# First norm weights loaded as four rows and turned into columns by VectorE, in a two-layer decoder trunk on eight cores

**Trace summary.** The page is one execution under the profiler, slowest core; times in us unless marked ns, Lnnn a source line. Parts: engine busy times, 40 slices in busy tenths (PEclk is TensorE's granted clock), DMA queues, the critical chain, the costliest instruction groups (busy, mean ns, idle before and its releaser), DMA issues.

```text
span 481.7 us, 6678 instructions; the slowest of 8 cores (480.9 to 481.7 us)
## 1 busy us (share of the span) xinstructions
PE 472.9 (98%) x2488; PEld 400.4 (83%) x2488; DVE 337.2 (70%) x556; ACT 302.3 (63%) x485; POOL 56.2 (12%) x39
## 2 busy tenths in 40 slices
PE   7999999999999999999999999999999999999995
PEld 7787899888898888888898888888888787788984
DVE  2698899739645565679345464678776897787895
ACT  3796788734453545653527685866667966768773
POOL 0000000153920000097700000000000000000000
PEclk9999999999999999999999999999999999999998
DMA  7971244000310004000246553736837668545581
GB/s 189 273 249 46 94 173 172 0 1 0 131 45 1 0 1 175 1 0 1 98 165 221 178 209 135 252 110 202 272 126 236 228 233 267 198 148 179 180 284 57
DMA packets 21362, 66.64 MB, mean 138 GB/s; under 512 B 4051, under 2 KB 4435, under 8 KB 20947
## 3 DMA queue, kind: packets, MB, share of 16 engines
q1 hardware_dynamic: 21331, 66.23, 41.7%
HBM read 65.69 MB, written 0.52 MB: 137 GB/s over the span
## 4 chain that ended last, share of the span: by engine, by line
PE 96%; DMA 2%; DVE 1%; ACT 1%; SPq 0%; issue 0%; DVEq 0%; ACTq 0%
PE Z L453 18%; PE Z L455 17%; PE Z L454 17%; PE S L431 5%; PE Z L476 3%; PE Z L474 3%; PE Z L475 3%; PE S L617 3%; PE S L629 2%; DMA x_raw<-in_x 2%; PE Z L584 2%; PE Z L583 2%; PE Z L582 2%; PE S L773 1%; PE S L789 1%; PE S L539 1%
## 5 line engine op out<-in xcount | busy, mean ns | idle before, releaser
L1383 DVE TENSOR_TENSOR w_lo<-w_raw,w_hi 128x1024 fp32r<-128x1024 f32 x107 | 127.7, 1228 | 34.9 <-ACT w_hi L911 34.6
L911 ACT ACTIVATE w_hi<-w_raw 128x1024 fp32r<-128x1024 f32 x107 | 108.6, 1056 | 17.4 <-DMA w_raw<-in_a_in 7.0
L453 PE MATMUL Z<-w_hi,XS 128*128 128x512 f32 x192 | 78.0, 406 | 0.0
L455 PE MATMUL Z<-w_hi,XS 128*128 128x512 f32 x192 | 75.0, 391 | 0.0
L454 PE MATMUL Z<-w_lo,XS 128*128 128x512 f32 x192 | 74.9, 390 | 0.0
L2006 POOL TENSOR_TENSOR E<-E,T 128x512 f32<-128x512 f32 x14 | 23.9, 1705 | 179.6 <-ACT E L1030 179.1
L455 PEld LDWEIGHTS Z<-w_hi,XS 128*128 128x128 f32 x192 | 36.0, 188 | 7.7
L454 PEld LDWEIGHTS Z<-w_lo,XS 128*128 128x128 f32 x192 | 36.2, 188 | 6.3
L453 PEld LDWEIGHTS Z<-w_hi,XS 128*128 128x128 f32 x192 | 36.2, 188 | 6.3
L453 PE MATMUL Z<-w_hi,MHI 128*128 128x512 f32 x64 | 27.8, 434 | 0.0
L1512 DVE TENSOR_TENSOR E<-CW 128x512 f32<-128x512 f32 x28 | 26.8, 998 | 0.0
(11 more groups left out here) (306 smaller groups left out, 1069.5 us busy)
## 6 DMA issues: line engine op xcount, KB each, us to landing
w_raw<-in_a_in SPq DMA_DIRECT2D x39, 512.0 KB, 3.3
w_raw<-in_b_in SPq DMA_DIRECT2D x24, 512.0 KB, 4.3
w_raw<-in_mem_kv SPq DMA_DIRECT2D x16, 512.0 KB, 4.2
w_raw<-in_a_out SPq DMA_DIRECT2D x12, 512.0 KB, 3.3
w_raw<-in_b_out SPq DMA_DIRECT2D x12, 512.0 KB, 5.4
x_raw<-in_x SPq DMA_DIRECT2D x7, 512.0 KB, 13.6
w_raw<-in_kv SPq DMA_DIRECT2D x4, 512.0 KB, 3.4
MT<-in_memt SPq DMA_DIRECT2D x1, 1024.0 KB, 4.9
```

Of the source, the lines that this page charges most:

```text
L453: mm(bank(j), hi(k), wh, start=(n == 0), stop=False)
L455: ins = mm(bank(j), lo(k), wh, start=False, stop=end)
L911: A(w_hi[slot(u)][:, :, :], w_raw[slot(u)][:, :, :], ACT.Copy).then_inc(s_w_hi, 1)
L1383: TT(w_lo[slot(u)][:, :, :], w_raw[slot(u)][:, :, :], w_hi[slot(u)][:, :, :].bitcast(F32), ALU.subtract)\
```

**Old kernel.**

| what | value |
|---|---|
| time, median of 2 runs | 483.76 us (483.52 to 484.01) |
| the profiled execution's own time | 483.5 us |
| its span, slowest core | 481.7 us (480.9 to 481.7 over the cores) |
| PE busy | 472.9 us, 98% of the span |
| DVE busy | 337.2 us, 70% |
| ACT busy | 302.3 us, 63% |
| chain that ended last | PE 96%, DMA 2%, DVE 1%, ACT 1% |
| mean granted TensorE clock, over the cores | 0.996 to 1.000 |
| dummy matmuls recorded (two records each) | 40, first at 1.1 us, last start 7.2 us |

**Reference program.**

```python
def rms_norm(x, g):
    xf = x.astype(jnp.float32)
    y = xf * lax.rsqrt(jnp.mean(xf * xf, axis=-1, keepdims=True) + NORM_EPS)
    return (y * g.astype(jnp.float32)).astype(x.dtype)
...
    for layer in range(DEPTH):
        xn = rms_norm(h, pre_norm_g[layer])
        ...
            z = jnp.einsum('bsd,de->bse', xn, a_w_in[layer])
            q_pre, f_pre, i_in, g_main, mq, g_mem = split_cols(z, A_IN_SPLITS)
```

**Change tried.**

`pre_col` (128 partitions x 16 values, 64 bytes each in DRAM) was filled by one DMA from SyncE, second in its order. Now VectorE clears a 128 x 512 tile, ScalarE issues a DMA of the same 8 KB as four rows of 2 KB into partitions 0, 32, 64 and 96 (ahead of its table load), VectorE transposes the tile in blocks of 32 x 32 and copies the first column of each block into `pre_col`. SyncE's remaining issues move up by one place. The dummies are now 14 without a break and 2 behind the first high part of x, 16 in place of 20.

```diff
-WARM_PRE = 2
-WARM_X = 4
+WARM_X = 2
...
+        pre_rows = at("pre_rows", A1 + 4, [P, 32 * 2 * KB])
+        pre_turned = at("pre_turned", A1 + 6, [P, 2 * KB, 32])
...
             pe.wait_ge(s_set, 1)
             warm(WARM)
-            pe.wait_ge(s_pre, 16)
-            warm(WARM_PRE)
             pe.wait_ge(s_xhi_half, 1)
             warm(WARM_X)
...
             sp.dma_start(x_raw[:, 0, 0:HALF], t["x0"][0, 0, :, 0, :]).then_inc(s_x_first, 16)
-            sp.dma_start(pre_col[:, :, :], t["pre"]).then_inc(s_pre, 16)
             sp.dma_start(w_raw[0][:, 0, :], t[src][i][:, 0, :]).then_inc(s_w_first, 16)
...
+            act.wait_ge(s_pre_zero, 1)
+            act.dma_start(pre_rows[0:P:32, :], t["pre"].rearrange("(q j) l k -> q (j l k)", q=4)).then_inc(s_pre_rows, 16)
             nc.scalar.preload_act_table_set("natural_log_exp_and_others")
-            act.wait_ge(s_pre, 16)
+            act.wait_ge(s_pre, 1)
             act.wait_ge(s_x_first, 16)
             A(XS[:, 0, 0, 0, :], x_raw[:, 0, 0:HALF], ACT.Copy, scale=pre_col[:, 0, 0:1]).then_inc(s_xhi_half, 1)
...
-            dve.wait_ge(s_pre, 16)
+            nc.vector.memset(pre_rows[:, :], 0.0).then_inc(s_pre_zero, 1)
+            dve.wait_ge(s_pre_rows, 16)
+            nc.vector.transpose(pre_turned[:, :, :], pre_rows[:, :].rearrange("p (j c) -> p c j", c=2 * KB)).then_inc(s_pre_turned, 1)
+            dve.wait_ge(s_pre_turned, 1)
+            COPY(pre_col[:, :, :].rearrange("p l k -> p (l k)"), pre_turned[:, :, 0]).then_inc(s_pre, 1)
+            dve.wait_ge(s_pre, 1)
```

More of the change, by code:

```diff
@@ L267, in build @@
         S = ctx.enter_context(nc.psum_tensor("S", [P, BANKS, HALF], F32))
+        s_pre_zero, s_pre_rows, s_pre_turned = sem("s_pre_zero"), sem("s_pre_rows"), sem("s_pre_turned")
         s_pre, s_first, s_const = sem("s_pre"), sem("s_first"), sem("s_const")
```

**After the run.** Change in run time: +1.0%.

The changed kernel is slower: ratio 1.0102 to the kernel before, 95% interval 1.0088 to 1.0116. In two of its seven runs (552.2 and 559.6 us) four cores had a mean granted clock of only 0.81 to 0.88, so all times and ratios here, those of the experiments too, go by runs without this. Its other five took 488.01 to 489.36 us, median 488.33, against 483.55 us before (483.46 to 484.01, 6 runs): 4.8 us more.

A forecast was written before the change was run, and what follows sets the result against it. The prediction took TensorE as the bound (98% busy), with the change acting only on its waits at the start. It summed 483.8 - 0.5 - 0.4 = 482.9 us, range 482.1 to 484.0 us.

The forecast's parts named there:

- what bounds the start: Start of the kernel: TensorE waits for the first weight half, idle 1.40 us, then x block 1, idle 0.27 us.
- longer in steps, but off the path: Norm weights' load at the start: clear, four packets, transpose and copy take more steps but delay nothing.
- some two microseconds of slack: First split of x, begun at 5.26 us: may slip about two microseconds before the weight half stops being last.
- the way to a slower time: Before the first matmul: fewer dummies, longer gap, 3.5 us at half pace costing 1.7 us; 484.6 us, no separate chance.
- the gain of 0.5 + 0.4 us: Loads at the start: both savings together, 0.9 us, should stay to the end of the kernel.
- The 0.5 us: SyncE's issues at the start: norm weights' issue removed ahead of both transfers, 0.42 us, 0.47 us to the next issue.
- The 0.4 us: DMA engines at the start: 128 packets of 64 bytes leave them, estimated to gain 0.3 to 0.6 us.

**Why the prediction was wrong.**

It forecast 482.9 us, a gain of 0.9 us; the kernel lost 4.8 us, to 488.33 us.

**Right: what bounds the start.** TensorE waits in the first 15 us and hardly behind them, and what delays the first operands delays the end. The loss stands at the first matmul of x block 1 (16.9 to 20.1 us against 14.2 to 15.0), and on the slowest core 4.7 of the 5.2 us are carried to the end of the span.

**Wrong, and the main cause: "longer in steps, but off the path".** The norm weights' new way was taken to be hidden: they had some two microseconds of slack before the first weight half stops being the last operand of the first matmul. The prediction counted steps (clear, four packets, transpose, copy) and never priced the landing on another queue. Those steps are indeed cheap: 0.48, 1.03 and 0.17 us. The landing is not: the rows, issued by ScalarE at 1.58 us, were there at 7.1 to 9.9 us, where the columns had come by 5.3 us. They then took the weight half's place as the last operand. With the same rows issued by SyncE, second in its order, and everything else of the change kept, they were there at 3.6 to 4.8 us and the kernel took 483.66 us, ratio 1.0006 (0.9994 to 1.0018). That one run clears shape, transpose, copy and dummies. The main cause of the 4.8 us is that the small DMA was moved off SyncE's queue, where it stood second, onto ScalarE's, beside SyncE's loads. (That run also had the table load early again; with the table load early and the rows still on ScalarE's queue the kernel took 488.23 us.) With the old 128 small packets on ScalarE's queue the weights were late too (7.2 to 9.2 us). With all of SyncE's loads held back ScalarE's DMA landed in 1.9 to 2.1 us, so it is late because of those loads. How much of that is the second queue and how much the place in the order was not separated, since on SyncE's queue the rows also stood ahead of the weight half; and what holds them back is open: on one core of the changed kernel they had not moved although no packet at all moved from 4.5 to 5.0 us.

**The clock, named as the way to a slower time, did fall, but for another reason.** The prediction let the four missing dummies open a gap before the first matmul and priced the slower pace at 1.7 us. The dummies alone, put into the kernel before, gave 483.50 us, ratio 0.9997, clock 1.00. The gap came from the late weights: TensorE paused 2.0 to 5.3 us, and the granted clock fell to 0.50 on all cores for some 3 to 7 us, with first matmuls at 0.85 us a pair in place of 0.45. The price came near the guess by luck, as the gap behind it was another: with 36 dummies ahead, which keep the clock at 1.00, the changed kernel took 486.28 us, 2.05 us less. The other 2.6 us are nearly all plain lateness of the first matmul.

**Wrong or not shown: the gain of 0.5 + 0.4 us.** The 0.5 us stood for SyncE's freed issue slot. The slot was indeed freed, and the weight half was issued at 1.18 us in place of 1.65; what that is worth without the late weights was not tried. The 0.4 us stood for the small packets, which were held to slow the DMA engines to 33 GB/s from 4.0 to 4.5 us. That reading was wrong: none of them moved in that half microsecond, and with four rows in their place, issued by SyncE, the same core moved 29 GB/s in it. Nor does a gain show in that run's time (483.66 us, ratio 1.0006). Its first matmul came at 6.7 to 8.7 us against 8.2 to 9.2 before, but with the old packets kept and only four dummies fewer it came at 6.2 to 9.1 us, so the packets cannot be credited with that. And x block 1 began at 13.4 to 15.3 us against 14.2 to 15.0, with up to 1.15 us of idle time in front of it. SyncE issued its load 0.6 us later there than before, which may have used up a gain, so the run bounds the sum of both and not the packets' share alone.

**What to carry to other kernels.**

By this case, a small transfer that the start hangs on belongs near the head of the queue that carries the bulk, not alone on a second queue beside it: issued at the same 1.58 us, it came by 4.8 us in the first place and as late as 9.9 us in the second. Price a moved DMA by its landing under the traffic of its new place, never by its bytes or packets. When an operand may slip, look at what TensorE does meanwhile: here about 2 of the 4.8 us were the lower clock after the pause, and not the pause.

**What the runs showed of the hardware.**

- A DMA of 8 KB from ScalarE took 1.9 to 2.1 us to land with no other traffic and 5.5 to 8.3 us beside SyncE's loads. Of that, loads issued after it account for about 2.2 us in the median (6.6 us against 8.8 us for its first use, one execution each).
- DMA engines do not always work while a DMA waits: in the changed kernel core 5 moved nothing from 4.5 to 5.0 us, though ScalarE's DMA, issued at 1.58 us, moved only from 9.0 us on.
- The first x half too, issued at 0.74 us ahead of all else, landed unevenly once ScalarE also issued a DMA: in 2.7 to 3.5 us before, in 2.6 to 3.2 us with the rows on SyncE, but in 5.3 to 6.0 us on three of eight cores of the changed kernel and in 5.1 to 6.4 us on all with the 128 small packets there. Why is open: it took up to 5.4 us as well where it was issued only after the rows had landed.
- Whether a pause of TensorE brings the clock down was not settled by its length. With the old columns on ScalarE's queue, cores with pauses of 3.16, 3.16 and 3.50 us kept 1.00, and those with 3.08, 3.27, 3.41 and 3.56 us fell to 0.50. In other runs the clock fell after 1.74 us (only two SyncE transfers ahead of the rows) and 1.98 us (changed kernel), and did not after 1.69 us (before) and 1.71 us (four dummies fewer).
- A 32 x 32 block transpose of 128 x 512 float32 on VectorE took 1.03 to 1.06 us.
